# A gated-linear-attention prompt pass on two 128-token chunks built from block levels, in a one-core decoder-layer kernel

**Profile.** How to read it: one execution, slowest core, us unless ns; L and a number is a source line. 1 busy time by engine, 2 the same in 40 slices (tenths; PEclk the granted TensorE clock), 3 DMA queues, 4 the chain that set the end, 5 groups by cost and what they waited for, 6 DMA issues and landing times.

```text
span 2492.9 us, 47167 instructions
## 1 busy us (share of the span) xinstructions
PE 2452.3 (98%) x19106; PEld 2385.9 (96%) x19106; DVE 1360.8 (55%) x1555; ACT 989.3 (40%) x1037; POOL 162.2 (7%) x182
## 2 busy tenths in 40 slices
PE   8999999999999999999999999999999999999997
PEld 8999999999999998898888989999999999999997
DVE  6555554554556545544565465655555555555554
ACT  5333333333333334454455543444333333333332
POOL 0000000000004200010000130020000000000015
PEclk9999999999999999987898999999999999999998
DMA  5445445444444443251121544454445445445444
GB/s 210 168 152 185 168 157 182 168 167 167 183 170 151 176 163 131 102 192 69 67 81 71 188 176 169 169 185 170 184 164 191 184 166 189 183 167 189 184 166 139
DMA packets 67109, 401.72 MB, mean 161 GB/s; under 512 B 8706, under 2 KB 11426, under 8 KB 31696
## 3 DMA queue, kind: packets, MB, share of 16 engines
q1 hardware_dynamic: 62960, 386.86, 43.4%
q0 software_dynamic: 4080, 13.88, 1.6%
HBM read 391.43 MB, written 9.27 MB: 161 GB/s over the span
## 4 chain that ended last, share of the span: by engine, by line
PE 93%; DVE 2%; issue 2%; ACT 1%; POOL 1%; DMA 0%; DVEq 0%; SPq 0%; ACTq 0%; POOLq 0%
PE bank L1345 29%; PE bank L1351 29%; PE bank L1346 28%; PE bank L386 1%; PE bank L407 1%; PE bank L425 1%; ACT w_hi L618 1%; DVE w_lo L946 1%; PE bank L1479 0%; PE bank L423 0%; PE bank L370 0%; POOL scratch L596 0%; PE bank L1586 0%; PE bank L1477 0%; PE bank L1537 0%
## 5 line engine op out<-in xcount | busy, mean ns | idle before, releaser
L618 ACT ACTIVATE w_hi<-raw 128x2048 fp32r<-128x2048 f32 (+1 forms) x404 | 705.4, 1746 | 1238.0 <-PE bank L1351 1194.6
L946 DVE TENSOR_TENSOR w_lo<-raw,w_hi 128x2048 fp32r<-128x2048 f32 (+1 forms) x404 | 843.9, 2089 | 467.1 <-ACT w_hi L618 467.1
L1345 PE MATMUL bank<-x_hi,w_hi 128*128 128x264 f32 (+1 forms) x3440 | 898.9, 294 | 1.1 <-DVE x_lo L1289 1.1
L1346 PE MATMUL bank<-x_lo,w_hi 128*128 128x264 f32 (+1 forms) x3440 | 882.4, 289 | 0.0
L1345 PEld LDWEIGHTS bank<-x_hi,w_hi 128*128 128x128 f32 x3440 | 654.0, 190 | 21.4 <-issue 15.6
L1346 PEld LDWEIGHTS bank<-x_lo,w_hi 128*128 128x128 f32 x3440 | 653.8, 190 | 0.1
L1345 PE MATMUL bank<-y_hi,w_hi 128*128 128x264 f32 (+1 forms) x2368 | 598.1, 288 | 6.1 <-DVE y_lo L1248 5.6
L1346 PE MATMUL bank<-y_lo,w_hi 128*128 128x264 f32 (+1 forms) x2368 | 596.5, 287 | 0.0
L1351 PE MATMUL bank<-x_hi,w_lo 128*128 128x264 f32 (+1 forms) x3440 | 491.9, 293 | 0.0
L1351 PEld LDWEIGHTS bank<-x_hi,w_lo 128*128 128x128 f32 x3440 | 455.5, 191 | 4.0 <-issue 2.3
L1345 PEld LDWEIGHTS bank<-y_hi,w_hi 128*128 128x128 f32 x2368 | 447.1, 189 | 7.4 <-DVE y_lo L1248 6.9
(11 more groups left out here) (255 smaller groups left out, 1217.9 us busy)
## 6 DMA issues: line engine op xcount, KB each, us to landing
raw<-in_w_in SPq DMA_DIRECT2D x176, 1024.0 KB, 4.8
raw<-in_w_out SPq DMA_DIRECT2D x128, 704.0 KB, 4.0
raw<-in_w_proj SPq DMA_DIRECT2D x52, 1024.0 KB, 4.8
raw<-in_w_merge SPq DMA_DIRECT2D x32, 1024.0 KB, 4.9
raw<-in_w_o SPq DMA_DIRECT2D x16, 1024.0 KB, 4.8
scratch<-in_state_in POOLq DMA_DIRECT2D x8, 512.0 KB, 3.6
out_state_s<-scratch POOLq DMA_DIRECT2D x8, 512.0 KB, 4.8
hT<-in_xT SPq DMA_DIRECT2D x4, 560.0 KB, 7.2
```

Source lines behind the costliest of these rows:

```text
L618: act.activation(w_hi[:, b, 0:kt * P], raw[:, b, 0:kt * P], ACT.Copy).then_inc(hi_split, 1)
L946: dve.tensor_tensor(w_lo[:, b, 0:kt * P], raw[:, b, 0:kt * P], w_hi[:, b, 0:kt * P].bitcast(F32), ALU.subtract).then_inc(lo_split, 1)
L1345: pe.matmul(out, w, x[0][:, k, 0:T], start=(k == ks[0]), stop=False)
L1346: pe.matmul(out, w, x[1][:, k, 0:T], start=False, stop=False)
```

**Timings so far.**

| | before |
|---|---|
| time, median of 3 runs | 2495.36 us (2492.14 to 2497.21) |
| the profiled execution: its own time / its span | 2494.72 / 2492.9 us |
| busy: TensorE matmul / VectorE / ScalarE / GpSimd | 98% / 55% / 40% / 7% |
| chain of waits: share on TensorE | 93% |
| granted TensorE clock, mean | 0.976 |

**Task.**

```python
def gla_scan(q, k, v, logg, s0, chunk):
    # exact recurrence S_t = diag(a_t) S_{t-1} + k_t^T v_t,  o_t = q_t S_t; 4 heads, DK = 128, DV = 256
    def step(S, xs):
        qc, kc, vc, gc = xs
        b = jnp.cumsum(gc, axis=1)
        decay = jnp.exp(jnp.where(causal, b[:, :, None] - b[:, None, :], -jnp.inf))
        att = jnp.einsum('bthd,bshd,btshd->bhts', qc, kc, decay)
        o = (jnp.einsum('bhts,bshv->bthv', att, vc)
             + jnp.einsum('bthd,bhdv->bthv', qc * jnp.exp(b), S))
        S = (S * jnp.exp(b[:, -1])[..., None]
             + jnp.einsum('bshd,bshv->bhdv', kc * jnp.exp(b[:, -1:] - b), vc))
        return S, o

y = x * rsqrt(mean(x * x) + eps) * gain          # final norm
```

**Modification.** The chunk becomes 128 tokens (CK = 64, two halves), so there are two chunks. VectorE sums the log decays in a binary tree (blocks of 2, 4, ... 128) and ScalarE takes their exponentials at once. The attention matrix of a chunk starts from its undecayed diagonal (`raw_products`, `pick_diagonal`). Then for block sizes 1, 2, ... 64, one per slab, `level` multiplies all keys with the queries of the later blocks (8 matmuls of 64 columns for the two chunks and four heads), `pick_level` copies what belongs to that level under a mask, and `update` multiplies queries and keys in place by the decay of the neighbouring block. After seven levels the scaled queries and keys serve the state as they are. Transposes, keys-by-values and outputs are of 128 rows, all issued through `beside`. The band matmuls, the exponentials over all token pairs and the rolled loops are gone. The 16 slabs and their weight matmuls stay.

Apart from that, in the final norm GpSimd multiplies each tile by its gain while the last FFN still runs, VectorE squares the last tile, the multiplication by rstd goes over four tiles at a time, and two of the four output DMAs are issued by ScalarE's queue.

```diff
-CK = 16
+CK = 64
 CP = 2 * CK
 NCP = NP_ // CP
+LEVELS = 7
...
+        table = at(2112, 1072)
+        def sums():
+            tok, met, o = {1: spl[:, :, 0:NP_]}, {1: spl[:, :, M0:TA]}, 2112
+            for dst, n, hs in ((tok, NP_, (2, 4, 8, 16, 32, 64, 128)), (met, NM, (2, 4, 8))):
+                for h in hs:
+                    dst[h] = at(o, GH, n // h)
+                    o += GH * n // h
+            return tok, met
+        dec, dec_meta = sums()
+        attT = at(3232, NCP * GH, CP)
+        S = at(4256, GH, DV)
+        v_rows = at(5280, 1024)
...
+        def halves(a, h, side):
+            return a.rearrange("p g (b two x) -> p g b two x", two=2, x=h)[:, :, :, side]
+        def by_block(a, h, side, n):
+            b = a.rearrange("p g (b two) -> p g b two", two=2)[:, :, :, side]
+            return b.unsqueeze(3).broadcast_to([P, GH, n // (2 * h), h])
...
                 pool.tensor_tensor(ow[:, j % 4], ow[:, j % 4], rsum[:, j % 4], ALU.mult).then_inc(on_g, 1)
             residual_squares(2, W_OUT, TR)
-            residual_squares(3, N_PAIRS - KD // 2, TR)
-            for m in range(KD - 4, KD):
+            pool.wait_ge(bank_free, 2 * N_PAIRS - KD)
+            zero_acc(3)
+            with pool.Fori(0, KD - 1) as m:
+                pool.wait_ge(bank_free, 2 * N_PAIRS - KD + m + 1)
+                pool.wait_ge(acc_done, 2 * KD + m)
+                h = hT[:, bass.ds(m, 1), 0:TR]
+                add_square(h, 2 * KD + m + 1, TR)
+                pool.tensor_tensor(h, h, gains[:, 3, bass.ds(m, 1)].unsqueeze(2).broadcast_to([P, 1, TR]),
+                                   ALU.mult).then_inc(y_gain, 1)
+            pool.wait_ge(rstd_done, 4)
+            pool.wait_ge(y_gain, KD - 1)
+            for m in range(KD - 4, KD - 1):
                 h = hT[:, m, 0:TR]
-                pool.tensor_tensor(h, h, gains[:, 3, m:m + 1].broadcast_to([P, TR]), ALU.mult).then_inc(y_gain, 1)
-            pool.wait_ge(rstd_done, 4)
-            for m in range(KD - 4, KD):
-                h = hT[:, m, 0:TR]
-                pool.wait_ge(y_gain, m - KD + 5)
                 pool.tensor_tensor(h, h, rstd[:, 0:TR], ALU.mult).then_inc(y_last, 1)
...
                 if e == 6:
                     act.wait_ge(swa_pe, 3)
                     act.activation(pTs, bank[3][:, 0:P], ACT.Copy).then_inc(swa_act, 1)
                     act.activation(pTs_meta, bank[3][0:NM, P:2 * P], ACT.Copy).then_inc(swa_act, 1)
-                    key_decay(act, 1)
+                    act.wait_ge(g_log, 10)
+                    act.activation(table, table, ACT.Exp, scale=1.0 / TAU).then_inc(g_decay, 1)
+                    act.activation(spl, spl, ACT.Exp, scale=1.0 / TAU).then_inc(g_decay, 1)
+                    act.wait_ge(g_decay, 2)
+                    act.activation(a_smp[:], spl[:, :, NP_:TR], ACT.Copy).then_inc(prep_act, 1)
...
+            def value_rows(n, q):
+                act.wait_ge(g_vt, 2 * n + q + 1)
+                if n:
+                    act.wait_ge(g_kv, n)
+                else:
+                    act.wait_ge(g_up, 2)
+                act.activation(v_rows[:, 512 * q:512 * q + 512], rows_bank(n, q)[:], ACT.Copy).then_inc(g_vtok, 1)
+            def key_rows(n):
+                act.wait_ge(g_kt, n + 1)
+                act.activation(k_rows, keys_bank(n)[:], ACT.Copy).then_inc(g_ktok, 1)
+            def out_tiles(c):
+                act.wait_ge(g_o, c + 1)
+                for j in range(2):
+                    act.activation(chunk(oT[:, 4 * j:4 * j + 4], c), o_bank(c, j)[:].rearrange("p (a b) -> p a b", a=4),
+                                   ACT.Copy).then_inc(g_oT, 1)
+            def gate_r(m):
+                act.activation(r_sg, r_act[:], ACT.Sigmoid).then_inc(r_sig, 1)
+                act.wait_ge(r_done, m + 1)
+                act.activation(y3_hi[:, m], r_act[:], ACT.Copy).then_inc(rhi_done, 1)
+            for e in range(8, 24):
+                half, b = GATE_A + e // 2, e % 2
+                split_hi(half + 1, b, KD)
                 act.wait_ge(bank_free, 2 * half + b + 1)
-                gate_a(half, slice(c + 8, c + 9) if isinstance(c, int) else bass.ds(c + 8, 1))
...
+                if e < 16:
+                    gate_a(half, slice(e, e + 1))
+                else:
+                    gate_r(e - 16)
+                if e == 10:
+                    for q in range(2):
+                        value_rows(0, q)
+                    key_rows(0)
+                if e in (13, 14):
+                    value_rows(1, e - 13)
+                if e == 15:
+                    key_rows(1)
+                if e == 16:
+                    out_tiles(0)
+                if e == 18:
+                    for q in range(2):
+                        value_rows(2, q)
+                    key_rows(2)
+                if e == 19:
+                    out_tiles(1)
...
+                    for h in (2, 4, 8, 16, 32, 64, 128):
+                        if h > 2:
+                            dve.wait_ge(g_log, h.bit_length() - 2)
+                        two = dec[h // 2].rearrange("p g (b two) -> p g b two", two=2)
+                        dve.tensor_tensor(dec[h], two[:, :, :, 0], two[:, :, :, 1], ALU.add).then_inc(g_log, 1)
+                    for h in (2, 4, 8):
+                        if h > 2:
+                            dve.wait_ge(g_log, h.bit_length() + 5)
+                        two = dec_meta[h // 2].rearrange("p g (b two) -> p g b two", two=2)
+                        dve.tensor_tensor(dec_meta[h], two[:, :, :, 0], two[:, :, :, 1], ALU.add).then_inc(g_log, 1)
+                if e == 7:
+                    dve.wait_ge(g_decay, 2)
+                    dve.wait_ge(g_att, 1)
+                    q = proj[:, GQ:GQ + GH, 0:NP_]
+                    dve.tensor_tensor(q, q, dec[1], ALU.mult).then_inc(g_qa, 1)
+                    dve.wait_ge(kx_copy, 1)
+                    for i, h in enumerate((1, 2, 4, 8)):
+                        if i:
+                            dve.wait_ge(kx_up, i)
...
+            def update(i):
+                h = 2 ** i
+                dve.wait_ge(g_att, i + 2)
+                if i == 0:
+                    dve.wait_ge(g_qa, 1)
+                else:
+                    dve.wait_ge(g_up, 2 * i)
+                q = halves(proj[:, GQ:GQ + GH, 0:NP_], h, 1)
+                dve.tensor_tensor(q, q, by_block(dec[h], h, 0, NP_), ALU.mult).then_inc(g_up, 1)
+                k = halves(proj[:, GK:GK + GH, 0:NP_], h, 0)
+                dve.tensor_tensor(k, k, by_block(dec[h], h, 1, NP_), ALU.mult).then_inc(g_up, 1)
+            def pick_diagonal(c):
+                dve.copy_predicated(attT[:, GH * c:GH * c + GH],
+                                    ident[:].bitcast(mybir.dt.uint32).unsqueeze(1).broadcast_to([P, GH, CP]),
+                                    bank[5 + c][:].rearrange("p (g t) -> p g t", g=GH)).then_inc(g_pick, 1)
+            def pick_level(i):
+                h = 2 ** i
+                n = CK // h
+                dve.wait_ge(g_pick, i + 2)
+                m = mask(h).bitcast(mybir.dt.uint32).unsqueeze(1).unsqueeze(3).broadcast_to([P, NCP * GH, n, h])
+                dve.copy_predicated(halves(attT, h, 1), m,
+                                    bank[4 if i % 2 else 7][:].rearrange("p (g b x) -> p g b x", g=NCP * GH, b=n)).then_inc(g_pick, 1)
+            def new_state(n):
+                dve.wait_ge(g_kv, n + 1)
+                if n == 0:
+                    for j in range(2):
+                        dve.tensor_copy(S[:, 2 * j:2 * j + 2], kv_bank(0, j)[:].rearrange("p (g v) -> p g v", g=2)).then_inc(g_S, 1)
+                else:
+                    dve.wait_ge(g_chunk, 1)
+                    dve.wait_ge(g_S, 4 * n - 2)
+                    dve.wait_ge(g_o, n)
+                    for h in range(GH):
+                        dve.scalar_tensor_tensor(S[:, h], S[:, h], a_chunk[:, h, n - 1:n],
+                                                 kv_bank(n, h // 2)[:, (h % 2) * DV:(h % 2 + 1) * DV],
+                                                 ALU.mult, ALU.add).then_inc(g_S, 1)
...
+                if e < 8 + LEVELS:
+                    update(e - 8)
+                split_lo(half + 1, b, KD)
+                if e == 8:
+                    dve.wait_ge(att_zero, 1)
+                    for c in range(NCP):
+                        pick_diagonal(c)
+                if e < 8 + LEVELS:
+                    pick_level(e - 8)
+                if e == 7 + LEVELS:
+                    dve.tensor_copy(a_chunk[:], dec[CP]).then_inc(g_chunk, 1)
+                if e in (12, 17, 20):
+                    new_state((12, 17, 20).index(e))
+                if e >= 16:
+                    silu_r(e - 16)
...
             for b in range(2):
                 residual(KD // 2 - 1, b, tile_first=True)
             ffn(FFN2, FT, x_hi, x_lo, TR, 2)
+            dve.wait_ge(bank_free, 2 * N_PAIRS)
```

(201 more changed lines are left out.)

312 lines of the change are left out of this document (51 added, 261 removed).

**Effect.** New time over old: 0.9551, so faster.

The kernel now takes 2383.12 us (median of 4 runs, 2379.39 to 2384.43) against 2494.55 us before in the same series: ratio 0.9551, 95% interval 0.9534 to 0.9567. The profiled execution has a span of 2377.6 us against 2492.9 us.

A forecast was written before the change was run, and what follows sets the result against it. The prediction took TensorE to bound the kernel, busy throughout the GLA pass. From 2495.4 us it took 93 us for the pass and 4 us for the end, giving 2398 us, range 2380 to 2420.

The forecast's parts named there:

- VectorE would not lead after the change: In a level slab, VectorE's scaling, w_lo, two updates and masked copy take an estimated 5 of the slab's 8 us.
- the price of a narrow fp32 matmul: In the GLA pass, 56 level matmuls, 8 raw products and 32 outputs at 0.36 to 0.40 us cost about 36 us.
- the forecast pass (150 us): GLA pass up to the first decode matmul: 142 us at full clock plus 8 us, against 243 before.
- the 8 us added: In the GLA pass, an estimated 8 us for low-clock stretches (start of pass, dense outputs) and small waits.
- the strongest way to the other side: Scattered fp32 matmuls hold the clock low through all 16 slabs: 142 us become 284, kernel near 2532 us; slower 0.02.
- the prediction's 4 us: At the kernel's end, four wider scalings instead of 12, GpSimd beside them, last square off GpSimd: about 4 us less.
- 93 + 4 = 97 us: Whole kernel: 93 us less in the GLA pass and 4 us less at the end, from 2495.4 us.

**Why the prediction held, and which price in it was wrong.**

**Main cause.** The kernel was 111 us faster (2383.1 against 2494.6 us) because the GLA pass, in which TensorE was busy throughout (242.0 of 243.1 us), fell to 137.5 us. The runs take these 105.6 us apart in three steps, each on top of the one before. First, rows: the old chunk pair of 32 tokens gave TensorE matmuls that contract over 32 rows, between weight matmuls of 128 rows. Contracting the old outputs over attention and keys-by-values over 128 rows, with nothing else changed but zero padding, brought the old kernel to 2443.3 us and its pass to 192.3 us: 51 us. Second, count: larger chunks need 32 outputs instead of 128, 12 keys-by-values instead of 36, 36 transposes instead of 108, and 56 levels instead of 256 band matmuls. At the steps of the traces that is an estimate of 96 x 0.22 + 24 x 0.45 + 72 x 0.12 + 256 x 0.12 - 56 x 0.22 = 59 us of TensorE's time. But with most outputs, keys-by-values and band matmuls left out on top of the 128 rows, and the other engines' work kept, the pass still took 170.4 us: 22 us less. Third, the work of the other engines: the remaining 33 us came only with the whole change, which lightens VectorE and ScalarE as well. The second and third steps rest on a run with about the count of the new pass (1,051 records against 1,013), and no run made VectorE and ScalarE lighter alone, so the division between these two is approximate.

**VectorE had to get lighter too.** In that old pass of 170.4 us TensorE idled for 32 us, 18 us of it for VectorE's products and ScalarE's copies, and the granted clock was 0.89. The change cut VectorE's busy time in the pass from 141 to 72 us and ScalarE's from 126 to 51 us. The prediction said only that VectorE would not lead after the change, at an estimated 5 of a level slab's 8 us, which the trace bears out: VectorE is busy for 31.0 of 50.5 us of the level slabs, and the waits of TensorE for other engines in the pass are two, 3.1 and 7.8 us. That the old chain on VectorE and ScalarE would have held up a lighter TensorE stood in no step of it.

**The step that was off: the price of a narrow fp32 matmul.** The prediction took 0.36 to 0.40 us for each level, raw product and output, from the length of a record and from steps of 0.34 us in the old trace. Those steps stand where outputs of 128 and of 32 rows take turns; with all of them over 128 rows they are 0.22 us in the same place. At 128 rows the price is 0.22 us, with 64 or 128 columns, between weight matmuls or in a block (2384.1 us with the levels in a block). For the 88 levels and outputs in the pass that is 13 us less than forecast. It is about the difference between the forecast pass (150 us) and the measured one (137.5 us), but partly by luck: the 8 raw products ran ahead of the pass (3 us less) and the keys-by-values took 0.45 instead of 0.6 us (2 us less), while waits and low clock took some 6 us more than the 8 us added (an estimate: what is left of the pass at these steps). The levels contracted over 32 rows cost 0.56 us each and brought the kernel to 2418.1 us. The Trainium skill, in "TensorE: Matmul & The Clock Gate", Why this matters for your kernels, has a single matmul of 32 rows take the same time as one of 128. Four keys-by-values in a row agree with that: 3.75 us with 32 rows at a granted clock of 0.50, 1.97 us with 128 rows at 1.00. Between matmuls of 128 rows this trace does not agree (0.56 against 0.22 us, the gaps before and behind included), and the measurement decides.

**The clock.** The prediction added 8 us for low clock and waits and named, as the strongest way to the other side, that scattered fp32 matmuls hold the clock low through all 16 slabs. They don't: over the level slabs the granted clock is 1.00. What held it low before was the 32-row matmuls between those of 128: with 128 rows the old pass ran at 0.99 instead of 0.87, and with 32-row levels the new level slabs ran at 0.78. These are means over stretches in which the clock changes between its two levels, 1.2 and 2.4 GHz (0.50 and 1.00), and TensorE was busy nearly all the time in all four. Whether the few rows or the short gaps around them bring the clock down, no run separates. Against the 8 us, waits alone took 11 us, 7.8 us of them the new one ahead of the decode matmuls, where the old outputs had covered the work of ScalarE and VectorE; with most outputs left out of the old kernel, it waited there too, for 6.6 us.

**Ahead of the pass** 6.3 us were gained that the prediction left out. In the old trace the first transposes waited 1.5 us there, and between 1080 and 1100 us the granted clock was 0.70 against 0.83 after; how the 6.3 us divide was not tried. A part is scatter: the old kernel with edits to the pass began it between 1137.2 and 1140.2 us, the new one with such edits at 1135.3 us, where these two profiles have 1140.3 and 1134.0 us.

**The final norm** gave 4.05 us (17.85 to 13.8 us), as the prediction's 4 us. The wider instructions are the smaller part: VectorE's scalings took 5.6 us instead of 7.0 us. Of the three wide ones the first took 1.26 us and the others 1.79 us each; GpSimd multiplied beside all three, and why they differ was not tried. VectorE's reciprocal, which needs the last square, began 2.2 us after VectorE's start on the last FFN tile instead of 4.0 us (1.8 us less), and the span ended 4.2 us behind VectorE's last multiplication instead of 5.1 us.

**Sum.** Forecast 93 + 4 = 97 us, measured 111 us between medians (115 us between the profiles). 2383 us lies inside 2380 to 2420 us, near its lower end: the levels and outputs were priced too high and the time ahead of the pass was left out, both on the same side.

**What to carry to other kernels.**

Price a small matmul by its rows beside those of its neighbours: between 128-row matmuls, a contraction over 32 rows cost 2.5 times what one over 128 rows cost, and it took the clock down as well; padding with zero rows to 128 was worth 50 us here without any change of the algorithm. Count matmuls, since at 128 rows each two-record fp32 matmul of 32 to 128 columns cost 0.22 us. And when TensorE's load is cut, look for what holds next (here 170 us, with VectorE's and ScalarE's old work kept) and for work that a removed matmul had covered (here a wait of 7.8 us).

**What the runs showed of the hardware that was not expected.**

- A fp32 matmul of 32 rows set between weight matmuls of 128 rows cost 0.56 us against 0.22 us at 128 rows, with the same columns, although it does a quarter of the products.
- The granted clock fell with TensorE busy: 93 of 93 us busy at a mean of 0.78 with 32-row levels, 62 of 62 us busy at 1.00 with 128-row levels.
- The place of a 128-row fp32 matmul, in a block or scattered among weight matmuls, made no difference (0.21 and 0.22 us).
